# Second up product: two sets of seven half products in chunk pairs 1 to 6, with weight sums added on GpSimd

## The chip, the cores and the metric

The kernel runs on one NeuronCore of a Trainium2 chip. The metric is the device time of one execution in microseconds (us), the median of several runs. The engines are named as in the profile: PE (TensorE, the matmuls), ACT (ScalarE), DVE (VectorE), POOL (GpSimd) and SP (SyncE, which only issues transfers).

## What is computed

Two transformer blocks in a row, on 256 positions of 2048 features in fp32. The change lies in the feed-forward part of the second block (`D_FF_2` is 5632):

```python
def swiglu(h, w_in, w_down):
    gu = h @ w_in
    gate, up = jnp.split(gu, 2, axis=-1)
    return (jax.nn.silu(gate) * up) @ w_down

x = x + swiglu(rmsnorm(x, norm_ffn_g), w_ffn_in, w_ffn_down)
```

`h @ w_in` is the second up product (2048 x 11264 weights), the product with `w_down` the second down product. The rest (the first block, the projections and the two attentions) is the same before and after.

## The kernel before

**fp32 as three products.** A weight block is `KB` = 2 tiles of 128 rows by 512 columns, [128 x 1024] in SBUF. ACT casts it to a rounded `w_hi` (`split_unit` on ACT, L1785), DVE subtracts that from the weights and writes the rest `w_lo` (`split_unit` on DVE, L3315), and PE adds hi x hi, hi x lo and lo x hi into PSUM. `w_hi` and `w_lo` are rings of four (`RING`): ACT may cast unit n only when PE has used unit n-4 (`block_used`), DVE subtracts after the cast (`hi_ready`), and PE starts a unit when its `w_lo` is there (`lo_ready`). ACT, DVE and PE take the units in one order, a tuple written out by hand.

**A chunk pair.** The up product has 11 chunk pairs i = 0 to 10: 512 columns of the gate half (e = 0) and the same 512 of the up half (e = 1), each with 8 weight blocks j. A whole unit `("all", e, j, 0)` multiplies one block by both 128-row halves of `h`: 12 matmuls of 128x512. In pairs 1 to 9 the four blocks (e, j) = (0,0), (0,1), (1,0), (1,1) aren't multiplied as four whole units: seven half products of 6 matmuls each (`T1`, `B11`, `T2`, `T3`, `B21`, `T4`, `B22`, a fast 2 x 2 scheme) give the same sums. `SEVEN` is the order of these 7 half and 12 whole units, and `one_of_seven` (L2465 to L2467) multiplies the halves; L2494 to L2496 are the whole units.

**Where weights come from.** SP loads plain blocks into a ring of four `raw` buffers (`load_unit`), each when the raw unit four back has its `w_lo`. The halves `T1` to `T4` need sums of weight blocks (T1 = B11+B12, T3 = B12+B22, T2 = T1+B22, T4 = T2+B21 by their loads). They are made by DMAs on POOL's queue that add onto SBUF (`t_add`, L1127, `accum_op`), one set in two buffers `t_raw` (in `u_rows` and `a_raw`): `t_open` copies the first terms and adds the second, `t_second` and `t_third` add once more in place, each after the earlier sum's `w_lo` was made. That is 6 DMAs of 512 KB a pair on POOL's queue, and 15 raw loads on SP's.

**Sums of the other operand.** `halves_of_a` makes four sums of halves of `h` on DVE, in pair 0.

**What DVE and ACT do besides.** Within pair i, DVE finishes pair i-1 after its fourth unit: `drain_up` (two subtractions that read PSUM, L3369; two scaled products `ff<-u_rows,rstd,ff` with both tensors in SBUF, L3373) and `lower_plane` (a copy, L3379); later `lower_joined`, `swiglu_side` (L3388), `add_p` and `gate_sums` (PSUM results added up). ACT has `upper_plane`, which waits for `drain_up`, ahead of its cast of the sixth unit, and `copy_p1`, `upper_joined`, `swiglu_side`, `gate_rows`.

**The down product** has two chunk pairs, with two and three sets of halves (`DownGemm.TWO`, `THREE`), whose weight sums come by the same DMAs.

Of the kernel before, what the change touches and what calls it, by code (L numbers as in the profile page):

```python
# [103 lines left out]
class SevenGemm(Gemm):  # L104
# [5 lines left out]
    def __init__(self, *args):  # L110
# [7 lines left out]
        self.raws = [(i, n) for i in range(self.pairs) for n, u in enumerate(self.units(i)) if u[0][0] != "T"]  # L118
        self.dry = self.total - len(self.raws)

    def seven(self, i):
        return self.FIRST <= i <= self.LAST

# [117 lines left out]
def two_blocks(nc, x, c, w_ada, b_ada, g_norm1, w_in, b_gates, g_head_a, rpb, w_out, g_norm2, w_up,  # L241
# [68 lines left out]
    with ctx:  # L310
# [137 lines left out]
        t_raw = [a[:, FT - 4:FT, :].rearrange("p (k a) s -> p k (a s)", k=KB) for a in (u_rows, a_raw)]  # L448
        a_full = u_rows[:, FT - 8:FT - 4, :]
# [260 lines left out]
        UP2_ADDED = 6 * UP2_COPIED  # L710

# [99 lines left out]
        def _(sp):  # L811
# [124 lines left out]
            def load_unit(g, i, n):  # L936
                name, e, j, _ = g.units(i)[n]
                if name[0] == "T":
                    return
# [37 lines left out]
        def _(pool):  # L977
# [180 lines left out]
            for i in range(g_down2.pairs):  # L1158
# [26 lines left out]
        def _(act):  # L1185
# [633 lines left out]
            for i in range(g_up2.pairs):  # L1819
                seven = g_up2.seven(i)  # L1820
                for n in range(len(g_up2.units(i))):
# [4 lines left out]
                    if n == (16 if seven else 11):  # L1826
# [24 lines left out]
            for i in range(g_down2.pairs):  # L1851
                for n in range(len(g_down2.units(i))):
# [46 lines left out]
        def _(pe):  # L1899
# [553 lines left out]
            def one_of_seven(i, n, name):  # L2453
# [15 lines left out]

            def stream_up2():  # L2470
# [3 lines left out]
                for i in range(g.pairs):  # L2474
                    us = g.units(i)
                    for n, (name, e, j, _) in enumerate(us):
# [6 lines left out]
                        if name != "all":  # L2483
                            one_of_seven(i, n, name)
# [1072 lines left out]
```

## Time and profile before

| what | value |
|---|---|
| median of 3 runs | 2558.42 us (2556.92 to 2565.84) |
| profiled execution: its time, its span | 2558.6 us, 2556.8 us |
| PE busy | 2525.5 us, 99% of the span |
| DVE, ACT, POOL busy | 1803.5, 1322.8, 302.9 us |
| bytes moved by DMA | 628.51 MB |

The span runs from the first to the last instruction; the execution's own time has 1.8 us around it. Busy time is the union of an engine's instructions, so that an engine at 99% has next to no gaps between its instructions. The chain that ended last is followed back from the last instruction, and its shares tell which engine's work set the end.

### The profile page before, as it was taken

How to read it: one execution, taken by the hardware profiler on the slowest of the kernel's cores; microseconds unless marked ns; L12 is line 12 of the kernel's file. 1: busy time of each engine (PE TensorE's matmuls, PEld its weight loads, DVE VectorE, ACT ScalarE, POOL GpSimd, SP SyncE). 2: the span in 40 equal slices, each digit the busy share in tenths (PEclk: the TensorE clock that was granted, in tenths of full speed). 3: DMA queues.
4: the chain of work that ended last, by engine and by line, in shares of the span. 5: the costliest groups of instructions: out<-in, count | busy, mean ns of one | idle time of the engine just before them, and what ended most of it. 6: DMA issues, size and time to landing. Idle time of an engine off the chain costs nothing.

```text
span 2556.8 us, 30828 instructions
## 1 busy us (share of the span) xinstructions
PE 2525.5 (99%) x11410; PEld 2054.8 (80%) x11410; DVE 1803.5 (71%) x2052; ACT 1322.8 (52%) x1653; POOL 302.9 (12%) x347
## 2 busy tenths in 40 slices
PE   7999999999999999999999999999999999999998
PEld 3887888878888888888888877888888888888887
DVE  4969889967777776655565678556666777767666
ACT  2453456455555555444554467454555555555454
POOL 0021133100000000000100135002011111101110
PEclk9999999999999999999999999999999999999999
DMA  9979988967888877666577543655789999998985
GB/s 379 413 250 347 309 264 271 347 196 242 279 259 269 264 237 211 196 200 210 189 231 221 179 147 119 194 193 178 230 242 264 266 277 277 269 268 232 298 227 190
DMA packets 389892, 628.51 MB, mean 246 GB/s; under 512 B 122101, under 2 KB 122477, under 8 KB 389261
## 3 DMA queue, kind: packets, MB, share of 16 engines
q1 hardware_dynamic: 344560, 511.25, 60.8%
q0 software_dynamic: 38192, 113.43, 15.9%
q10 hardware_dynamic: 7020, 2.26, 0.6%
q8 instruction: 72, 1.18, 0.2%
q14 instruction: 48, 0.39, 0.0%
HBM read 600.64 MB, written 2.10 MB: 236 GB/s over the span
## 4 chain that ended last, share of the span: by engine, by line
PE 87%; DMA 5%; DVE 4%; ACT 2%; issue 1%; POOL 0%; SPq 0%; ACTq 0%; DVEq 0%
PE gp L1908 20%; PE gp L1910 20%; PE gp L1909 20%; PE gp L2494 4%; PE gp L2495 4%; PE gp L2496 4%; PE gp L2506 2%; PE gp L2507 2%; PE gp L2508 2%; DMA u_rows<-in_w_ffn_in_dram 1%; DMA raw<-in_w_ffn_down_dram 1%; DVE w_lo L2566 1%; DMA raw<-in_w_ffn_in_dram 1%; DVE w_lo L3315 1%; DMA proj<-in_w_ada_dram 1%
## 5 line engine op out<-in xcount | busy, mean ns | idle before, releaser
L2566 DVE TENSOR_TENSOR w_lo<-raw,w_hi 128x1024 fp32r<-128x1024 f32 x612 | 757.0, 1241 | 416.9 <-ACT w_hi L1193 414.8
L1193 ACT CAST w_hi<-raw 128x1024 fp32r<-128x1024 f32 x612 | 640.8, 1051 | 658.0 <-PE gp L1910 539.8
L1908 PE MATMUL gp<-w_hi,h_hi 128*128 128x512 f32 x1932 | 762.8, 395 | 1.3 <-DVE w_lo L2566 1.2
L1910 PE MATMUL gp<-w_hi,h_lo 128*128 128x512 f32 x1932 | 752.6, 390 | 0.0
L1909 PE MATMUL gp<-w_lo,h_hi 128*128 128x512 f32 x1932 | 752.4, 389 | 0.0
L1908 PEld LDWEIGHTS gp<-w_hi,h_hi 128*128 128x128 f32 x1932 | 362.9, 188 | 84.7 <-issue 8.0
L3315 DVE TENSOR_TENSOR w_lo<-raw,w_hi 128x1024 fp32r<-128x1024 f32 x246 | 299.4, 1223 | 179.0 <-ACT w_hi L1785 176.4
L1910 PEld LDWEIGHTS gp<-w_hi,h_lo 128*128 128x128 f32 x1932 | 362.8, 188 | 76.6
L1909 PEld LDWEIGHTS gp<-w_lo,h_hi 128*128 128x128 f32 x1932 | 363.1, 188 | 73.7 <-issue 0.2
L1785 ACT CAST w_hi<-raw 128x1024 fp32r<-128x1024 f32 x246 | 257.5, 1052 | 253.5 <-DMA raw<-in_w_ffn_in_dram 99.0
L2494 PE MATMUL gp<-w_hi,h_hi 128*128 128x512 f32 x560 | 218.4, 390 | 0.4 <-DVE w_lo L3315 0.4
L2496 PE MATMUL gp<-w_hi,h_lo 128*128 128x512 f32 x560 | 217.9, 389 | 0.0
L2495 PE MATMUL gp<-w_lo,h_hi 128*128 128x512 f32 x560 | 217.9, 389 | 0.0
L1014 POOL DMA_DIRECT2D ada_ring<-in_w_ada_dram x128 | 69.1, 540 | 640.5 <-DVE gate L2693 356.6
L1909 PE MATMUL gp<-w_lo,a_hi 128*128 128x512 f32 x352 | 136.9, 389 | 0.0
L1910 PE MATMUL gp<-w_hi,a_lo 128*128 128x512 f32 x352 | 136.9, 389 | 0.0
L1908 PE MATMUL gp<-w_hi,a_hi 128*128 128x512 f32 x352 | 136.9, 389 | 0.0
L2693 DVE SCALAR_TENSOR_TENSOR ada_sum<-ada_ring,c_act,ada_sum 128x1024 f32<-128x1024 f32 x96 | 123.0, 1284 | 6.7 <-DMA ada_ring<-in_w_ada_dram 6.2
L2494 PEld LDWEIGHTS gp<-w_hi,h_hi 128*128 128x128 f32 x560 | 105.1, 188 | 23.9 <-DVE w_lo L3315 1.6
L2496 PEld LDWEIGHTS gp<-w_hi,h_lo 128*128 128x128 f32 x560 | 105.2, 188 | 21.9
L2495 PEld LDWEIGHTS gp<-w_lo,h_hi 128*128 128x128 f32 x560 | 105.1, 188 | 21.5
L2506 PE MATMUL gp<-w_hi,a_hi 128*128 128x512 f32 x292 | 113.8, 390 | 0.9 <-DVE w_lo L3315 0.9
(444 smaller groups left out, 2870.9 us busy)
## 6 DMA issues: line engine op xcount, KB each, us to landing
raw<-in_w_in_dram SPq DMA_DIRECT2D x248, 512.0 KB, 4.5
raw<-in_w_up_dram SPq DMA_DIRECT2D x176, 512.0 KB, 4.5
raw<-in_w_ffn_in_dram SPq DMA_DIRECT2D x167, 512.0 KB, 6.0
ada_ring<-in_w_ada_dram POOLq DMA_DIRECT2D x128, 512.0 KB, 5.7
raw<-in_w_down_dram SPq DMA_DIRECT2D x88, 512.0 KB, 4.3
raw<-in_w_ffn_down_dram SPq DMA_DIRECT2D x83, 512.0 KB, 5.8
proj<-in_w_ada_dram SPq DMA_DIRECT2D x64, 512.0 KB, 8.7
raw<-in_w_out_dram SPq DMA_DIRECT2D x64, 512.0 KB, 5.0
```

The costliest lines, as they stand in the source:

```text
L1193: nc.scalar.copy(w_hi[:, s], raw[:, r]).then_inc(hi_ready, 1)
L1785: nc.scalar.copy(w_hi[:, b % RING], src).then_inc(hi_ready, 1)
L1908: mm(o, hi[:, kt0 + kt, ps], w_hi[:, s, k, :], start=n == 0, stop=False)
L1909: mm(o, hi[:, kt0 + kt, ps], w_lo[:, s, k, :], start=False, stop=False)
L1910: return mm(o, lo[:, kt0 + kt, ps], w_hi[:, s, k, :], start=False, stop=n == g.kts - 1)
L2494: mm(o, h_hi[:, kt, ps], w_hi[:, s, k, :], start=opens, stop=False)
L2495: mm(o, h_hi[:, kt, ps], w_lo[:, s, k, :], start=False, stop=False)
L2496: last = mm(o, h_lo[:, kt, ps], w_hi[:, s, k, :], start=False, stop=closes)
L2506: mm(o, hi, w_hi[:, s, k, :], start=opens, stop=False)
L2566: V.tensor_tensor(w_lo[:, s], raw[:, g.raw_slot(e, j)], w_hi[:, s].bitcast(F32), ALU.subtract).then_inc(lo_ready, 1)
L2693: V.scalar_tensor_tensor(dst, ring, c_act[:, bass.ds(k, 1)], dst, ALU.mult, ALU.add).then_inc(ada_summed, 1)
L3315: V.tensor_tensor(w_lo[:, s], src, w_hi[:, s].bitcast(F32), ALU.subtract).then_inc(lo_ready, 1)
```

## The change

- In chunk pairs 1 to 6 (`two(i)`) the order `TWO` takes the place of `SEVEN`: blocks j = 0 to 3 of both halves go through two sets of seven half products (m = 0 and 1), 14 half and 8 whole units. Pairs 7 to 9 keep one set, pairs 0 and 10 stay whole.
- In these six pairs B11, B12 and B22 of each set are loaded once each on POOL's queue (`b_load`) into buffers of their own; B11 and B22 serve their half products from there (`slotted`). T1, T3 and T2 are added in place on POOL (`merge`, a `tensor_tensor` add of 128x1024 in SBUF); T4 is still made by a DMA that adds (`t_third`). ACT's cast of T1, T2 and T3 waits for the add (`merged`).
- `halves_of_a` runs a second time for the second set, its results in tiles of `a_raw`, `a_hi` and `a_lo` that aren't in use yet; steps 0 to 2 in pair 0, step 3 in pair 1.
- The side work of DVE, ACT and SP moves to other unit numbers (`at(i, plain, one, two)`), `drain_up` and `lower_plane` stay after the fourth unit.
- In the down product, the sums of the second pair are opened after units `E1 + 3` and `E1 + 10` of the first pair, and its third set after unit 2 of the second pair, instead of after the first pair's `T4` units.

```diff
+    TWO = ((half("B11", 0), half("B11", 1)) + whole(0, 4) + (half("T1", 0), half("T1", 1)) + whole(0, 5)
+           + (half("T3", 0), half("T3", 1)) + whole(0, 6) + (half("T2", 0), half("T2", 1))
+           + (half("B21", 0), half("B21", 1)) + whole(0, 7) + (half("T4", 0), half("T4", 1))
+           + whole(1, 4, 5) + (half("B22", 0), half("B22", 1)) + whole(1, 6, 7))
...
+            def merge(i, name, m, other):
+                t = t_of(g_up2, name, m)
+                nc.gpsimd.tensor_tensor(t, t, other, ALU.add).then_inc(merged, 1)
             pool.wait_ge(block_used, g_up2.block0 + 1)
-            for i in range(g_up2.FIRST, g_up2.LAST + 1):
-                if i > g_up2.FIRST:
-                    pool.wait_ge(lo_ready, g_up2.find(i - 1, "T4") + 1)
+            for i in range(g_up2.FIRST, g_up2.LAST_TWO + 1):
+                for m in range(2):
+                    if i > g_up2.FIRST:
+                        pool.wait_ge(lo_ready, g_up2.find(i - 1, "T4", m) + 1)
+                    b_load(i, "B11", m)
+                    b_load(i, "B12", m)
...
+                for m in range(2):
+                    b_landed(i, "B12", m)
+                    pool.wait_ge(lo_ready, g_up2.find(i, "B11", m) + 1)
+                    merge(i, "T1", m, t_of(g_up2, "B12", m))
+                for m in range(2):
+                    b_landed(i, "B22", m)
+                    pool.wait_ge(merged, BRANCH_MERGED + g_up2.added(i, "T1", m))
+                    merge(i, "T3", m, t_of(g_up2, "B22", m))
+                for m in range(2):
+                    pool.wait_ge(lo_ready, g_up2.find(i, "T1", m) + 1)
+                    merge(i, "T2", m, t_of(g_up2, "B22", m))
+                for m in range(2):
+                    t_third(g_up2, i, m)
...
-                    for m in range(2):
-                        pool.wait_ge(lo_ready, g_down2.find(i - 1, "T4", m) + 1)
+                    for m, n in ((0, g_down2.E1[i - 1] + 3), (1, g_down2.E1[i - 1] + 10)):
+                        pool.wait_ge(lo_ready, g_down2.unit(i - 1, n) + 1)
                         t_open(g_down2, i, m)
                     pool.wait_ge(p_added, UP2_ADDED + 8 * i)
+                    pool.wait_ge(lo_ready, g_down2.unit(i, 2) + 1)
...
+                if g is g_up2 and g.two(i) and name in ("T1", "T2", "T3"):
+                    act.wait_ge(merged, BRANCH_MERGED + g.added(i, name, m))
+                    src = t_of(g, name, m)
...
-                    if i and n == (8 if seven else 6):
+                    if i and n == g_up2.at(i, 6, 8, 9):
                         lower_joined(i - 1)
-                    if seven and n in (9, 12, 13):
-                        add_p(i, (9, 12, 13).index(n))
-                    if i and n == (11 if seven else 7):
+                    if seven and n in g_up2.at(i, (), (9, 12, 13), (14, 15, 16)):
+                        add_p(i, g_up2.at(i, (), (9, 12, 13), (14, 15, 16)).index(n))
+                    if i and n == g_up2.at(i, 7, 11, 12):
                         swiglu_side(i - 1)
```

On POOL, one middle chunk pair of the up product; `u_rows` and `a_raw` hold the weight buffers. Before, six DMAs a pair (the first terms of T1 and T3, the second terms, and the adds that make T2 and T4; the third of the last row is the next pair's first):

```order
L1127 DMA u_rows<-in_w_ffn_in_dram 128x2x512
L1127 DMA a_raw<-in_w_ffn_in_dram 128x2x512
L1127 DMA u_rows<-in_w_ffn_in_dram 128x2x512
L1127 DMA a_raw<-in_w_ffn_in_dram 128x2x512
L1127 DMA u_rows<-in_w_ffn_in_dram 128x2x512 x3
```

Now (L1204 is `b_load`, L1213 `merge`, L1175 the DMA that adds):

```order
L1204 DMA u_rows<-in_w_ffn_in_dram 128x2x512
L1204 DMA a_raw<-in_w_ffn_in_dram 128x2x512
L1213 TENSOR_TENSOR u_rows<-u_rows,a_raw 128x1024 x2
L1213 TENSOR_TENSOR a_raw<-a_raw,u_rows 128x1024
L1213 TENSOR_TENSOR a_raw<-a_raw 128x1024
L1213 TENSOR_TENSOR u_rows<-u_rows 128x1024
L1213 TENSOR_TENSOR u_rows<-u_rows,a_raw 128x1024
L1175 DMA u_rows<-in_w_ffn_in_dram 128x2x512 x2
```

The first two rows stand three times ahead of the adds (six loads); the four adding DMAs that made T1, T3 and T2 became six POOL adds, one after the other, and two adding DMAs stand behind them.

On DVE, the start of a middle chunk pair. `w_lo` rows are the units' subtractions, the rows from `u_rows<-gp0` to `ff<-ff` are `drain_up` and `lower_plane`. Before (one half unit, whole units around it):

```order
L3315 TENSOR_TENSOR w_lo<-u_rows,w_hi 128x1024
L3315 TENSOR_TENSOR w_lo<-raw,w_hi 128x1024 x3
L3369 TENSOR_TENSOR u_rows<-gp0,u_rows 128x512
L3369 TENSOR_TENSOR a_raw<-gp0,a_raw 128x512
L3373 SCALAR_TENSOR_TENSOR ff<-u_rows,rstd,ff 128x512
L3373 SCALAR_TENSOR_TENSOR ff<-a_raw,rstd,ff 128x512
L3379 COPY ff<-ff 128x2x512
L3315 TENSOR_TENSOR w_lo<-raw,w_hi 128x1024
```

Now:

```order
L3411 TENSOR_TENSOR w_lo<-u_rows,w_hi 128x1024 x2
L3411 TENSOR_TENSOR w_lo<-raw,w_hi 128x1024
L3411 TENSOR_TENSOR w_lo<-u_rows,w_hi 128x1024
L3472 TENSOR_TENSOR u_rows<-gp0,u_rows 128x512
L3472 TENSOR_TENSOR a_raw<-gp0,a_raw 128x512
L3476 SCALAR_TENSOR_TENSOR ff<-u_rows,rstd,ff 128x512
L3476 SCALAR_TENSOR_TENSOR ff<-a_raw,rstd,ff 128x512
L3482 COPY ff<-ff 128x2x512
L3411 TENSOR_TENSOR w_lo<-u_rows,w_hi 128x1024
```

The four units ahead of `drain_up` are now B11, B11, one whole, T1 (three halves in place of two, and B11 in front), and the unit right behind it is the second set's T1.

## Rows read from the trace of the kernel before

**Rows 1.** The page: span, busy time (share, instructions), shares of the chain

```profile
span 2556.8 us, 30828 instructions
PE 2525.5 (99%) x11410; PEld 2054.8 (80%) x11410; DVE 1803.5 (71%) x2052; ACT 1322.8 (52%) x1653; POOL 302.9 (12%) x347
PE 87%; DMA 5%; DVE 4%; ACT 2%; issue 1%; POOL 0%; SPq 0%; ACTq 0%; DVEq 0%
```

**Rows 2.** Busy by stretch: pairs 1 to 9 of the up product, then the down product

```profile
core 0: us, PE busy (x) PEld busy (x) DVE busy (x) ACT busy (x) POOL busy (x), PEclk, DMA share, GB/s
...
1890.00:2270.00 380.00, 379.58 (x1671) 313.09 (x1670) 279.62 (x287) 218.12 (x225) 54.79 (x53) 1.00 0.93 271
...
2314.00:2557.00 243.00, 234.01 (x1030) 192.79 (x1028) 157.59 (x164) 120.90 (x129) 28.43 (x27) 0.99 0.80 239
```

**Rows 3.** PE's waits, 1890 to 2270 and 2270 to 2557 (total, times, longest)

```profile
PE gp L2494 <- DVE w_lo L3315: 0.4, 2, 0.3
...
PE gp L2506 <- DVE w_lo L3315: 0.9, 1, 0.9
```

**Rows 4.** Timeline of PE (start, duration): a whole unit's start, a half's, the next

```profile
1991.35 0.39 PE L2494 MATMUL gp<-w_hi,h_hi 128*128 128x512 f32 x1
...
1994.07 0.39 PE L2465 MATMUL gp<-w_hi,h_hi 128*128 128x512 f32 x1
...
1995.43 0.39 PE L2494 MATMUL gp<-w_hi,h_hi 128*128 128x512 f32 x1
```

**Rows 5.** Timeline of DVE, two subtractions in a row; then the start of a pair

```profile
2001.12 2.35 DVE L3315 TENSOR_TENSOR w_lo<-raw,w_hi 128x1024 fp32r<-128x1024 f32 x2
...
2019.91 0.69 DVE L3369 TENSOR_TENSOR u_rows<-gp,u_rows 128x512 f32<-128x512 f32 x1
2020.51 0.68 DVE L3369 TENSOR_TENSOR a_raw<-gp,a_raw 128x512 f32<-128x512 f32 x1
2021.23 0.75 DVE L3373 SCALAR_TENSOR_TENSOR ff<-u_rows,rstd,ff 128x512 f32<-128x512 f32 x1
2021.90 0.74 DVE L3373 SCALAR_TENSOR_TENSOR ff<-a_raw,rstd,ff 128x512 f32<-128x512 f32 x1
2022.74 0.69 DVE L3379 COPY ff<-ff 128x1024 uint16<-128x1024 uint16 x1
2023.35 1.22 DVE L3315 TENSOR_TENSOR w_lo<-raw,w_hi 128x1024 fp32r<-128x1024 f32 x1
```

**Rows 6.** Timeline of POOL and DVE: POOL adds beside DVE work, three places

```profile
1760.11 2.55 POOL L1119 TENSOR_TENSOR gates<-gates 128x512 f32<-128x512 f32 x2 [6.89 <-DVE gates L3290]
...
1760.54 1.28 DVE L2675 TENSOR_TENSOR m_lo<-tp,m_hi 128x512 fp32r<-128x512 f32 x2
...
1737.90 3.54 POOL L1119 TENSOR_TENSOR gates<-gates 128x512 f32<-128x512 f32 x2 [8.68 <-DVE gates L3290]
...
1738.33 1.94 DVE L2566 TENSOR_TENSOR w_lo<-raw,w_hi 128x1024 fp32r<-128x1024 f32 x1
1740.99 1.53 DVE L2566 TENSOR_TENSOR w_lo<-raw,w_hi 128x1024 fp32r<-128x1024 f32 x1 [0.72 <-ACT w_hi L1193]
...
1537.39 0.87 POOL L1109 TENSOR_TENSOR tmp<-tmp 128x383 f32<-128x383 f32 x1 [29.38 <-DVE tmp L3230]
```

**Rows 7.** A T4 add: its issue on POOL, ACT's cast of its result; DMA issues

```profile
1984.77 1.19 POOL L1127 DMA_DIRECT2D u_rows<-in_w_ffn_in_dram  x1 [11.13 <-DVE w_lo L3315]
...
1994.29 1.05 ACT L1785 CAST w_hi<-u_rows 128x1024 fp32r<-128x1024 f32 x1 [2.72 <-DMA u_rows<-in_w_ffn_in_dram]
1995.24 1.05 ACT L1817 CAST a_hi<-a_raw 128x1024 fp32r<-128x1024 f32 x1
...
u_rows<-in_w_ffn_in_dram POOLq DMA_DIRECT2D x36, 512.0 KB, 7.9
...
gate<-in_w_ffn_down_dram POOLq DMA_DIRECT2D x12, 512.0 KB, 9.6
```

**Rows 8.** Busy and granted clock around the one stretch at the lower clock

```profile
60.00:64.00 4.00, 3.32 (x24) 2.52 (x20) 1.36 (x3) 2.62 (x5) 0.00 (x0) 1.00 1.06 422
64.00:70.80 6.80, 6.17 (x16) 4.85 (x16) 5.63 (x7) 4.92 (x7) 0.00 (x0) 0.50 1.02 417
```

More of the change, by code:

```diff
@@ L117, in __init__ @@
         self.starts, self.total = starts, starts[-1] - starts[0]
-        self.raws = [(i, n) for i in range(self.pairs) for n, u in enumerate(self.units(i)) if u[0][0] != "T"]
+        self.raws = [(i, n) for i in range(self.pairs) for n, u in enumerate(self.units(i)) if not self.slotted(i, u[0])]
         self.dry = self.total - len(self.raws)
@@ L177, with two, sets, units @@
              + whole(1, 2, 3) + (half("B22"),) + whole(1, 4, 5, 6, 7))
+    TWO = ((half("B11", 0), half("B11", 1)) + whole(0, 4) + (half("T1", 0), half("T1", 1)) + whole(0, 5)
+           + (half("T3", 0), half("T3", 1)) + whole(0, 6) + (half("T2", 0), half("T2", 1))
+           + (half("B21", 0), half("B21", 1)) + whole(0, 7) + (half("T4", 0), half("T4", 1))
+           + whole(1, 4, 5) + (half("B22", 0), half("B22", 1)) + whole(1, 6, 7))
+    def two(self, i):
+        return self.FIRST <= i <= self.LAST_TWO
+    def sets(self, i):
+        return 2 if self.two(i) else 1
+    def units(self, i):
+        return self.TWO if self.two(i) else super().units(i)
+    def slotted(self, i, name):
+        return name[0] == "T" or self.two(i) and name in ("B11", "B22")
+    def at(self, i, plain, one, two):
+        return two if self.two(i) else one if self.seven(i) else plain
+    def landed(self, i, name, m):
+        k = i - self.FIRST
+        return {"B11": (2 * m, 32 * k + 16), "T4": (2 * m, 32 * k + 32), "B12": (2 * m + 1, 16 * k + 16),
+                "B22": (4 + m, 16 * k + 16)}[name]
+    def added(self, i, name, m):
+        return 6 * (i - self.FIRST) + {"T1": 1, "T3": 3, "T2": 5}[name] + m
 class DownGemm(SevenGemm):
@@ L1776, in split_unit @@
                 (name, _, _, m), b = g.units(i)[n], g.unit(i, n)
-                if name[0] == "T":
+                if g is g_up2 and g.two(i) and name in ("T1", "T2", "T3"):
+                    act.wait_ge(merged, BRANCH_MERGED + g.added(i, name, m))
+                    src = t_of(g, name, m)
+                elif g is g_up2 and g.two(i) and g.slotted(i, name):
+                    q, landed = g.landed(i, name, m)
+                    act.wait_ge(t_landed[q], landed)
+                    src = t_of(g, name, m)
+                elif name[0] == "T":
                     act.wait_ge(t_landed[2 * m + (name == "T3")], g.t_count(i, name, t_base(g, name, m)))
@@ L1789, in copy_p1 @@
                     act.wait_ge(p_added, 6 * (i - g_up2.FIRST))
-                act.wait_ge(block_used, g_up2.find(i, "B11") + 1)
+                act.wait_ge(block_used, g_up2.last(i, "B11") + 1)
                 nc.scalar.copy(p1_copy, tp[:, 1, :]).then_inc(p_copied, 1)
@@ L2457, in one_of_seven @@
                 if name == "T1":
-                    pe.wait_ge(s_parts, 3)
-                    if m:
+                    pe.wait_ge(s_parts, 3 + 2 * d)
+                    if m and d == 0:
                         pe.wait_ge(p_added, 6 * m)
-                if name == "B11" and m:
+                if name == "B11" and m and d == 0:
                     pe.wait_ge(p_copied, m)
                 for k in range(KB):
-                    hi, lo = seven_lhs(name, k)
-                    mm(o, hi, w_hi[:, s, k, :], start=g_up2.opens(name, 0) and k == 0, stop=False)
+                    hi, lo = seven_lhs(name, d, k)
+                    mm(o, hi, w_hi[:, s, k, :], start=g_up2.opens(name, d) and k == 0, stop=False)
                     mm(o, hi, w_lo[:, s, k, :], start=False, stop=False)
-                    last = mm(o, lo, w_hi[:, s, k, :], start=False, stop=g_up2.closes(name, 0, i) and k == KB - 1)
+                    last = mm(o, lo, w_hi[:, s, k, :], start=False, stop=g_up2.closes(name, d, i) and k == KB - 1)
                 last.then_inc(block_used, 1)
@@ L2475, in stream_up2 @@
                     us = g.units(i)
[L2476 removed]
+                    for n, (name, e, j, d) in enumerate(us):
                         b = g.unit(i, n)
@@ L3399, in _ @@
                     if i == 0 and 8 <= n < 11:
-                        halves_of_a(n - 8)
+                        halves_of_a(0, n - 8)
                     if i == 0 and n == 13:
-                        halves_of_a(3)
+                        halves_of_a(0, 3)
+                    if i == 0 and n in (11, 12, 14):
+                        halves_of_a(1, (11, 12, 14).index(n))
+                    if i == 1 and n == 1:
+                        halves_of_a(1, 3)
                     if i and n == 3:
```

96 lines of the change are left out of this document (68 added, 28 removed).

## The prediction

> **What bounds the kernel now.** I read the page first: PE is busy for 2525.5 of 2556.8 us, and 87% of the chain that ended last is PE's [rows 1]. Then the stretch that changes: in pairs 1 to 9 PE is busy for 379.58 of 380 us, at the full clock, while DVE has 279.6, so about a quarter of its time free, and POOL 54.8 [rows 2]. PE's list of waits for that stretch holds 0.4 us, for the down product 0.9 us [rows 3]. So PE is the bound; a matmul saved is time saved, as long as nobody makes PE wait, and there is at most a microsecond or two to win beside the matmuls. The price of a matmul is its spacing: a whole unit starts at 1991.35 and the next unit at 1994.07, 2.72 us for 12; the half takes 1.36 for 6 [rows 4]; that is 0.227 us each.
>
> **What is saved.** A pair had 7 half and 12 whole units, 7 x 1.36 + 12 x 2.72 = 42.16 us. It will have 14 and 8: 40.80. That is 1.36 us a pair, 36 matmuls in six pairs, **8.2 us**. More than that and the 1.3 us of waits can't be won: 2558.6 - 9.5 = 2549.1 at best, 0.4%.
>
> **What DVE has to do in a pair.** 22 subtractions in place of 19. Two in a row take 2.35 [rows 5], so 1.13 each: 24.9 us. `swiglu_side` is one more of the kind, 1.1; `drain_up` and `lower_plane` are 3.4 us (2019.91 to 2023.35), of which the two scaled products 0.67 each; `add_p` and `gate_sums` are six of the 0.60 kind. Some 34 us of 40.8. That alone would fit.
>
> **What the POOL adds cost, and whom.** Two adds of 128x512 took 2.55 us while DVE worked from PSUM (1760.11), and 3.54 when a subtraction fell between them (1737.90) [rows 6]. The subtraction that started at 1738.33 took 1.94 in place of 1.22, and the next one, at 1740.99, 1.53. The extra is what the other had left to run: the first add would have ended about 1739.2, the subtraction ran from about 1739.05 to 1740.27, the second add from there to 1741.4, and the third waited for that. So a POOL add and a DVE instruction with both inputs in SBUF don't run together; whoever came first finishes, and the two take turns. DVE work that reads PSUM isn't touched (1760.54: two in 1.28, as in rows 5). An add of 128x1024 isn't in the trace. From 0.87 us for 383 elements and 1.27 for 512 [rows 6] it lies between twice the larger, 2.5, and the slope through both, 2.9; below, the rate of the smaller gives 2.3. I take 2.5, twice the nearest row. The Trainium skill, GPSIMD Engine Reference, section 3.1, gives 4497 ns for 2048 elements of such an add; half of that is an estimate of 2.25 us, with which the forecast below would come out some 5 us lower.
>
> This makes a budget by itself: 22 subtractions, `swiglu_side` and the two scaled products need 24.9 + 1.1 + 1.3 = 27.3 us of SBUF pairs, six adds 15.0: 42.3 us in a pair that PE could do in 40.8 and did in 42.16. Packed without a gap the gain is already gone. And it can't be packed, as the order shows.
>
> **The walk through the start of a pair** (0 is where PE starts it; PE's times by 1.36 and 2.72). The cast of a unit waits for the unit four back. B11 of set 0 is cast when B22 of set 0 of the pair before is used, at -6.8, and its `w_lo` is there at -4.3. From then POOL's queue has T1, T1, T3, T3, T2, T2 in a row.
> - T1 of set 0 is added from -4.2 to -1.7. DVE's second B11 subtraction, ready at -4.1, waits, runs to -0.7, and that of the whole unit follows to 0.4. T1 of set 1 is added from 0.3 to 2.8.
> - The last unit of the pair before ends at 0, T1 of set 0 is cast by 1.3, but its subtraction waits for the add: 2.6 to 3.8. The next add (T3) takes 3.7 to 6.2. The two subtractions of `drain_up` from PSUM run beside it; the first scaled product waits until 6.0, then a T3 add until 9.1, the second product until 9.7, the T2 add until 12.0.
> - Only now come T1 of set 1's subtraction, to 13.1, and if the `lower_plane` copy had to wait as well, to 13.7. PE is through B11, B11, whole, T1 at 6.8. It waits **6.3 to 6.9 us**; I take 6.6.
>
> Without the turns the same chain would be 1.3 + 1.2 + 3.4 + 1.2 = 7.1, a wait of 0.3. Queued behind DVE's wait are all later subtractions, and behind ACT's `upper_plane`, which needs the scaled products, the casts of the sixth unit and on; T3 of set 0 then costs PE some 0.3 more. No row shows whether that copy (one input, all SBUF) takes turns with POOL. The Trainium skill, SBUF — State Buffer, section Who interferes with whom, says that copies in VectorE's two-port modes contend with GpSimd too; by that rule the wait is 6.9 and the forecast 2 us higher, without it 6.3 and 2 us lower.
>
> **T4.** It still comes by a DMA, issued when T2's `w_lo` is there. In the shifted walk that is at about 21.6. The DMA lands 7.9 us after its issue in the middle of 36, and 9.5 in the one shown, on which ACT waited 2.7 [rows 7]; cast and subtraction add 2.4: 32.0 to 33.6. PE, 6.9 us late, is at T4 at about 31.7; set 1's T4 follows by the same path, 1.8 later and behind the first on the queue. Wait 0.3 to 2.5 in all; fewer transfers a pair (10 on SP's queue and 8 on POOL's, 18 for 21) speak for the lower half: 1.2.
>
> **The clock.** After a stretch in which PE was busy for 3.32 of 4 us, it ran 6.8 us at the lower level (1.2 GHz, share 0.50), 16 matmuls where 30 would fit [rows 8]: 3.2 us lost. PE's waits in the stretches of rows 3 don't come near 6.6 us, so they show no case of it. I expect the level to fall in each; part of the stretch falls in the wait itself, and what PE loses then is partly taken off its wait at T4. Between 0 and 3.2, I take 1.7.
>
> **Edits that I cost at nothing.** The second `halves_of_a` is at most two subtractions' worth and four small ones, some 5 us once, in pair 0 and 1, where a whole unit gives DVE 2.72 us for 1.13 of subtraction; uncovered it would be those 5 us. SP's raw ring has ten loads a pair for 22 units, so each is asked for earlier than before; its transposes go behind the load of unit 12, and only `upper_joined` and `lower_joined` follow them. POOL's loads of B11, B12 and B22 are issued at the earlier T4 and B22, 7 us or more ahead of their use. In the down product the second pair's first two sets open later, but behind unit `E1 + 10` the first pair still has ten whole units and the second pair starts with eight, 49 us, for two DMAs of 9.6 us in a row [rows 7]; the third set opens about where the second pair starts and has some 27 us for the same 19. Uncovered: one landing, 10 us; and the other way they leave the loads that made PE wait 0.9 us alone, a gain of up to 1.
>
> **The sum.** -1.36 + 6.6 + 0.3 + 1.2 + 1.7 = +8.4 us a pair, six pairs: +50.6. On the profiled execution's 2558.6 that is 2609.2; the median is 0.2 lower: **2609**.
>
> **Rivals.**
> - *The clock stays up.* Same walk without 1.7: +40, 2599. For it: the other engines work on in the wait; against it: rows 8.
> - *The turns are milder.* If the scaled products don't take turns (both tensors in SBUF, but no row shows this form beside POOL), DVE loses one add less at each, PE waits some 4.8 in place of 6.6 and later units share it; without a clock loss -1.36 + 6.2 = 4.8 a pair, +29, 2588; less, if adds start earlier.
> - *The adds are hidden*, the case on the other side: they fall into DVE's free quarter and its PSUM work. It decides at two points: T1 of set 1 must be split by 6.8, and T4's DMA issued by 14 and landed by 22. Then the 8.2 us are won: 2550. The free 26% of DVE [rows 2] speaks for it, the 3.54 of rows 6 against it.
> - *Only T4 is late.* Hidden adds, but T4's DMA is issued at 13.7 and 16.0 and lands 8 to 9.5 later: T1 0.3 and T4 2.0 a pair against 1.36: +6, 2564.
> - That the change doesn't do what it says is out: the order of PE holds 36 matmuls fewer.
>
> **Chances.** Forecast 0.48; clock stays 0.22; milder turns 0.12; only T4 0.09; hidden 0.08; dearer than any of these 0.01. The upper end takes an add of 2.9 (a wait of 9.2), T3's 0.8, T4 and the clock at 1.7 each: -1.36 + 9.2 + 0.8 + 1.7 + 1.7 = 12, +72; with T4 at 2.5 and the clock at 3.2 as well it would be +86; I stop between, at 2640. The lower end, 2576, takes in most of the milder turns and leaves out the two hidden cases. About what a measurement of this kernel can tell from no change is 0.5%, 12.8 us: 2545.6 to 2571.2. Faster 0.01, the same 0.16 (hidden and only T4), slower 0.83.
>
> **What would show it.** PE's waits in pairs 1 to 6 on `w_lo`, 6 to 7 us at T1 of set 1, six times; POOL adds of 2.4 us stretched to 3.5, and subtractions and scaled products of 2 to 3 us; the clock's share at 0.5 behind each wait; pairs 7 to 9 unchanged at 42.2. Wrong if the adds stay near 2.5 with subtractions at 1.22 beside them, if PE's wait stands at T4 alone, or if the down product moves by over 2 us.

## The result, and the profile after

The median after the change is 2607.74 us (4 runs, 2605.42 to 2610.24) against 2558.33 us before (4 runs by now): ratio 1.0196, 95% interval 1.0183 to 1.0208. The forecast was 2609. The profiled execution took 2605.42 us, its span 2603.7, 46.9 more than before [rows 1]. It was the shortest of the four, so what follows accounts for 46.9 of the 49.4 us between the medians.

Where the 46.9 us came from, read off the start of each pair in PE's timeline: pairs 1 to 6 took 303.0 us in all, against 254.5 before (+48.5); pairs 7 to 9 took 0.95 more; the stretch from the down product's start to the end took 240.5 in place of 242.0 (-1.5); and pair 1 began 1.1 us earlier, at 1889.0 in place of 1890.2. That last term is put down to scatter: in the other runs pair 1 began anywhere from 1887.8 to 1890.4.

The page, the lines that answer to rows 1 (span; busy time; chain):

```profile
span 2603.7 us, 30868 instructions
...
PE 2534.1 (97%) x11374; PEld 2055.3 (79%) x11374; DVE 1881.1 (72%) x2076; ACT 1340.4 (51%) x1672; POOL 418.5 (16%) x395
...
PE 84%; DVE 6%; DMA 5%; issue 2%; ACT 2%; SPq 0%; POOL 0%; DVEq 0%; ACTq 0%
```

PE has the 36 matmuls fewer, and yet DVE's share of the chain rose from 4 to 6%. Busy time by stretch, pairs 1 to 6, then pairs 7 to 9, then the down product (answers to rows 2):

```profile
core 0: us, PE busy (x) PEld busy (x) DVE busy (x) ACT busy (x) POOL busy (x), PEclk, DMA share, GB/s
1889.00:2192.00 303.00, 263.70 (x1081) 211.00 (x1080) 258.69 (x209) 162.75 (x168) 150.25 (x82) 0.93 0.64 194
2192.00:2319.50 127.50, 127.16 (x560) 104.65 (x559) 94.84 (x97) 73.00 (x75) 18.17 (x18) 1.00 0.92 270
2363.20:2603.70 240.50, 232.55 (x1026) 192.27 (x1025) 157.64 (x163) 120.88 (x129) 28.35 (x27) 0.99 0.82 241
```

In pairs 1 to 6 PE now idles 39 us and runs at a mean clock of 0.93. DVE counts as busy for 258.7 us, 43 a pair, but much of that is waiting inside its instructions, as the timeline below shows (206.8 in the run with memsets for the adds, further down). PE's waits in that stretch (answers to rows 3):

```profile
PE tp L2561 <- DVE w_lo L3411: 36.5, 7, 6.4
PE gp L2561 <- DVE w_lo L3411: 1.8, 3, 1.0
PE gp L2590 <- DVE w_lo L3411: 1.0, 6, 0.2
```

The first row is T1 of set 1: 6.4 us in each of pairs 2 to 6, 4.4 in pair 1 (and 0.3 at T1 of set 0 there). The second is T4 of set 1 in three pairs, the third the unit behind it. Below, a wait is given by how much more than the usual 0.227 us lies between the starts of two matmuls, which comes out some 0.16 longer than the idle time listed here.

Pair 4 starts on PE at 2039.41. Its timelines of PE, POOL and DVE (start, duration, engine, line, what; in brackets the idle time before and its releaser) answer to rows 4 to 6:

```profile
2045.99 0.39 PE L2563 MATMUL tp<-w_hi,s_ops 128*128 128x512 f32 x1
2052.73 0.79 PE L2561 MATMUL tp<-w_hi,a_hi 128*128 128x512 f32 x1 [6.36 <-DVE w_lo L3411]
2053.32 0.63 PE L2562 MATMUL tp<-w_lo,a_hi 128*128 128x512 f32 x1
2053.75 0.63 PE L2563 MATMUL tp<-w_hi,a_lo 128*128 128x512 f32 x1
```

```profile
2035.34 6.79 POOL L1213 TENSOR_TENSOR u_rows<-u_rows,a_raw 128x1024 f32<-128x1024 f32 x2 [4.77 <-DVE w_lo L3411]
2042.10 3.38 POOL L1213 TENSOR_TENSOR a_raw<-a_raw,u_rows 128x1024 f32<-128x1024 f32 x1
2045.44 2.79 POOL L1213 TENSOR_TENSOR a_raw<-a_raw 128x1024 f32<-128x1024 f32 x1
2048.20 2.79 POOL L1213 TENSOR_TENSOR u_rows<-u_rows 128x1024 f32<-128x1024 f32 x1
2052.76 3.28 POOL L1213 TENSOR_TENSOR u_rows<-u_rows,a_raw 128x1024 f32<-128x1024 f32 x1 [1.77 <-DVE w_lo L3411]
```

```profile
2038.03 1.84 DVE L3411 TENSOR_TENSOR w_lo<-raw,w_hi 128x1024 fp32r<-128x1024 f32 x1 [1.50 <-ACT w_hi L1878]
2040.75 2.47 DVE L3411 TENSOR_TENSOR w_lo<-u_rows,w_hi 128x1024 fp32r<-128x1024 f32 x1 [0.88 <-ACT w_hi L1878]
2043.14 0.68 DVE L3472 TENSOR_TENSOR u_rows<-gp,u_rows 128x512 f32<-128x512 f32 x1
2043.74 0.68 DVE L3472 TENSOR_TENSOR a_raw<-gp,a_raw 128x512 f32<-128x512 f32 x1
2044.46 1.58 DVE L3476 SCALAR_TENSOR_TENSOR ff<-u_rows,rstd,ff 128x512 f32<-128x512 f32 x1
2045.95 2.83 DVE L3476 SCALAR_TENSOR_TENSOR ff<-a_raw,rstd,ff 128x512 f32<-128x512 f32 x1
2048.89 2.66 DVE L3482 COPY ff<-ff 128x1024 uint16<-128x1024 uint16 x1
2051.47 1.21 DVE L3411 TENSOR_TENSOR w_lo<-u_rows,w_hi 128x1024 fp32r<-128x1024 f32 x1
```

Read the two engines together. The rows fit if each instruction's row starts when its queue reaches it and its duration holds the time that it is kept waiting; an add that nobody keeps waiting takes 2.38 us, as pair 1 shows below. The scaled product that starts at 2045.95 is kept until the add of 2045.44 is over at 2048.23; the add that starts at 2048.20 is kept until that product is over at about 2048.7; the copy of 2048.89 is kept until that add is over at 2050.99; only then comes T1 of set 1's subtraction (2051.47 to 2052.68), and PE starts it at 2052.73. The two subtractions that read PSUM (2043.14, 2043.74) take 0.68 beside an add, as before.

An add that came first was not delayed: in pair 1 it took 2.38 us, and the subtraction that started during it took 2.13 in place of 1.22. In the same pair the scaled products read PSUM (they finish pair 0, which is whole), so they wait for nobody, 0.70 us each beside the add of 1893.76:

```profile
1883.59 2.38 POOL L1213 TENSOR_TENSOR u_rows<-u_rows,a_raw 128x1024 f32<-128x1024 f32 x1 [31.40 <-DVE w_lo L3411]
...
1884.93 2.13 DVE L3411 TENSOR_TENSOR w_lo<-u_rows,w_hi 128x1024 fp32r<-128x1024 f32 x1 [1.50 <-ACT w_hi L1878]
...
1893.76 3.37 POOL L1213 TENSOR_TENSOR a_raw<-a_raw 128x1024 f32<-128x1024 f32 x1
...
1894.80 1.40 DVE L3476 SCALAR_TENSOR_TENSOR ff<-gp,rstd,ff 128x512 f32<-128x512 f32 x2
```

The clock around the wait of pair 4, in the manner of rows 8 (columns as in the stretches above):

```profile
2046.00:2050.00 4.00, 0.37 (x2) 0.00 (x0) 3.90 (x3) 1.13 (x2) 4.00 (x2) 1.00 0.00 0
2050.00:2056.80 6.80, 4.07 (x10) 3.20 (x11) 6.80 (x4) 4.29 (x5) 4.27 (x2) 0.50 0.51 127
```

Each of the six pairs has such a stretch at the lower level (1.2 GHz, share 0.50), 6.8 us long in five of them, which begins inside the wait. PE then spaces its matmuls by 0.43: 56 of them in the six pairs, and six more, the first behind each wait, by 0.59.

### The profile page after: what moved, and what is told of

It is laid out like the page before. It is cut to its first block, busy times and chain, and to the rows that moved or that the text cites. A ratio compares the mean times of both kernels' runs of the same rounds, so it can differ in the third digit from the quotient of the medians.

```text
span 2603.7 us, 30868 instructions
## 1 busy us (share of the span) xinstructions
PE 2534.1 (97%) x11374; PEld 2055.3 (79%) x11374; DVE 1881.1 (72%) x2076; ACT 1340.4 (51%) x1672; POOL 418.5 (16%) x395
## 4 chain that ended last, share of the span: by engine, by line
PE 84%; DVE 6%; DMA 5%; issue 2%; ACT 2%; SPq 0%; POOL 0%; DVEq 0%; ACTq 0%
PE gp L2004 20%; PE gp L2006 20%; PE gp L2005 20%; PE gp L2590 3%; PE gp L2591 3%; PE gp L2592 3%; PE gp L2603 3%; PE gp L2604 3%; PE gp L2602 3%; DMA u_rows<-in_w_ffn_in_dram 2%; DVE w_lo L3411 2%; ACT w_hi L1878 1%; DVE ff L3476 1%; DMA proj<-in_w_ada_dram 1%; DVE w_lo L2662 1%
## 5 line engine op out<-in xcount | busy, mean ns | idle before, releaser
L1279 ACT CAST w_hi<-raw 128x1024 fp32r<-128x1024 f32 x612 | 639.5, 1050 | 658.3 <-PE gp L2006 534.4
L2004 PE MATMUL gp<-w_hi,h_hi 128*128 128x512 f32 x1932 | 762.8, 395 | 2.0 <-DVE w_lo L2662 1.9
L2006 PE MATMUL gp<-w_hi,h_lo 128*128 128x512 f32 x1932 | 752.6, 390 | 0.0
L2005 PE MATMUL gp<-w_lo,h_hi 128*128 128x512 f32 x1932 | 752.1, 389 | 0.0
L2004 PEld LDWEIGHTS gp<-w_hi,h_hi 128*128 128x128 f32 x1932 | 362.7, 188 | 86.3 <-issue 9.5
L2006 PEld LDWEIGHTS gp<-w_hi,h_lo 128*128 128x128 f32 x1932 | 362.6, 188 | 76.5
L2005 PEld LDWEIGHTS gp<-w_lo,h_hi 128*128 128x128 f32 x1932 | 362.9, 188 | 73.6 <-issue 0.2
L1878 ACT CAST w_hi<-raw 128x1024 fp32r<-128x1024 f32 x216 | 225.4, 1049 | 210.6 <-PE gp L2592 67.3
L2590 PE MATMUL gp<-w_hi,h_hi 128*128 128x512 f32 x464 | 184.3, 397 | 1.3 <-DVE w_lo L3411 1.2
L2591 PE MATMUL gp<-w_lo,h_hi 128*128 128x512 f32 x464 | 182.8, 394 | 0.0
L2592 PE MATMUL gp<-w_hi,h_lo 128*128 128x512 f32 x464 | 182.6, 394 | 0.0
L2005 PE MATMUL gp<-w_lo,a_hi 128*128 128x512 f32 x352 | 136.9, 389 | 0.0
L2006 PE MATMUL gp<-w_hi,a_lo 128*128 128x512 f32 x352 | 136.9, 389 | 0.0
L2603 PE MATMUL gp<-w_lo,a_hi 128*128 128x512 f32 x292 | 113.6, 389 | 0.0
L2604 PE MATMUL gp<-w_hi,a_lo 128*128 128x512 f32 x292 | 113.6, 389 | 0.0
L3411 DVE TENSOR_TENSOR w_lo<-u_rows,w_hi 128x1024 fp32r<-128x1024 f32 x63 | 88.5, 1405 | 33.8 <-ACT w_hi L1878 32.5
```

The source lines that it names most:

```text
L1279: nc.scalar.copy(w_hi[:, s], raw[:, r]).then_inc(hi_ready, 1)
L1878: nc.scalar.copy(w_hi[:, b % RING], src).then_inc(hi_ready, 1)
L2004: mm(o, hi[:, kt0 + kt, ps], w_hi[:, s, k, :], start=n == 0, stop=False)
L2005: mm(o, hi[:, kt0 + kt, ps], w_lo[:, s, k, :], start=False, stop=False)
L2006: return mm(o, lo[:, kt0 + kt, ps], w_hi[:, s, k, :], start=False, stop=n == g.kts - 1)
L2590: mm(o, h_hi[:, kt, ps], w_hi[:, s, k, :], start=opens, stop=False)
```

## The experiments

Each is the changed kernel with one edit, but for the last. The theory is the prediction's: a POOL add and a DVE instruction with its inputs in SBUF take turns, so DVE comes late to T1 of set 1; PE's wait lets the clock fall; T4 of set 1 is late by its transfer. Ratios are against the kernel before, run on the same chip.

| run | edit | median us | ratio, 95% interval |
|---|---|---|---|
| after | the change | 2607.74 | 1.0196 (1.0183 to 1.0208) |
| tiny_adds | adds of 8 elements | 2558.52 | 1.0002 (0.9992 to 1.0012) |
| writes | memsets for adds | 2556.92 | 0.9997 (0.9988 to 1.0007) |
| copies | copies for adds | 2565.54 | 1.0033 (1.0020 to 1.0045) |
| dve_adds | adds on DVE | 2574.08 | 1.0070 (1.0053 to 1.0087) |
| drain_late | drain two units later | 2608.96 | 1.0205 (1.0187 to 1.0223) |
| warm_pe | PE kept busy in the wait | 2602.29 | 1.0177 (1.0160 to 1.0194) |
| three_pairs | two sets in pairs 1 to 3 | 2582.34 | 1.0093 (1.0077 to 1.0110) |
| down_only | before, down product's part alone | 2556.13 | 0.9994 (0.9984 to 1.0003) |

**Are the adds the cause at all?**

```diff
-                nc.gpsimd.tensor_tensor(t, t, other, ALU.add).then_inc(merged, 1)
+                nc.gpsimd.tensor_tensor(t[:, :, 0:4], t[:, :, 0:4], other[:, :, 0:4], ALU.add).then_inc(merged, 1)
```

> The changed kernel, but each of the six POOL adds of a pair works on 8 elements of a partition in place of 1024, so nearly all of the adding of the weight sums is left out; waits, order, loads and DMAs stay. Theory (the adds take turns with DVE's subtractions and scaled products): PE's wait at T1 of set 1 falls from 6.5 us to 0.3 or less, subtractions beside the adds go back to 1.22 us, the scaled products to 0.75, the copy to 0.7; the clock stays at 1.00 in pairs 2 to 6; what is left is the wait on the T4 transfer, up to 2.5 us a pair. -1.36 + 0.3 + 0 to 2.5 = -1 to +1.5 a pair: 2551 to 2568. Rival (the order of units, the place of the drain, or POOL's queue is the cause): the wait at T1 of set 1 stays near 6.5 and the time near 2608.

Measured: no difference from the kernel before. DVE's groups in pairs 1 to 6 (line, engine, operation, tile, count, busy us, mean ns, idle before), first of the changed kernel, then of this one:

```profile
L3411 DVE TENSOR_TENSOR w_lo<-a_raw,w_hi 128x1024 fp32r<-128x1024 f32 x18 | 34.4, 1938 | 0.0
L3482 DVE COPY ff<-ff 128x1024 uint16<-128x1024 uint16 x6 | 14.6, 2440 | 0.6
...
L3476 DVE SCALAR_TENSOR_TENSOR ff<-u_rows,rstd,ff 128x512 f32<-128x512 f32 x5 | 7.9, 1575 | 0.2
```

```profile
L3411 DVE TENSOR_TENSOR w_lo<-a_raw,w_hi 128x1024 fp32r<-128x1024 f32 x18 | 22.0, 1220 | 0.1
...
L3482 DVE COPY ff<-ff 128x1024 uint16<-128x1024 uint16 x6 | 4.2, 695 | 0.6
...
L3476 DVE SCALAR_TENSOR_TENSOR ff<-u_rows,rstd,ff 128x512 f32<-128x512 f32 x5 | 3.8, 752 | 0.2
```

All three are back at the durations of rows 5, PE waits 0.4 at T1 of set 1, and the clock stays at 1.00 there. So nearly the whole cost hangs on the adds; the rival, that the order or the queue is the cause, falls. The run also tells that the 8.2 us of matmuls can't be had in this order even with adds that cost nothing: pairs 1 to 6 took 254.8 us, before 254.5. Of the 1.36 saved a pair, 0.4 goes at T1 of set 1, 0.3 to 1.0 at T4 of set 1, 0.3 at the unit behind it, and the rest in pieces of 0.1.

**Is it POOL's time, or its reads?**

```diff
-                nc.gpsimd.tensor_tensor(t, t, other, ALU.add).then_inc(merged, 1)
+                link(nc.gpsimd.memset(t, 0.0))
+                link(nc.gpsimd.memset(t, 0.0))
+                nc.gpsimd.memset(t[:, 0, :], 0.0).then_inc(merged, 1)
```

> The changed kernel, but each POOL add is replaced by memsets of zeros into the same buffer, two of 128x1024 and a half one, so POOL stays occupied about as long (some 2.3 us by my reckoning from other memsets of the trace) and reads no SBUF; the weight sums are left out (zeros). It separates two ways in which a POOL add can delay PE. Theory (the adds' two SBUF reads take turns with DVE): without reads no turns, PE's wait at T1 of set 1 falls to about 0.3, the T4 wait of 1 to 2.5 us remains, 2556 to 2570. Rival (POOL's adds are simply late, six in a row on one queue, and ACT's casts wait for them): the wait stays at 5 us or more, 2600 to 2610.

Measured: as fast as the tiny adds. POOL was busy for 125.8 us of the six pairs, and yet a subtraction and a scaled product beside its memsets took 1.23 and 0.75:

```profile
2014.00 0.96 POOL L1213 MEMSET u_rows<- 128x1024 f32 x1
2015.02 0.96 POOL L1214 MEMSET u_rows<- 128x1024 f32 x1
...
2014.24 1.23 DVE L3413 TENSOR_TENSOR w_lo<-raw,w_hi 128x1024 fp32r<-128x1024 f32 x1 [1.50 <-ACT w_hi L1880]
...
2019.42 0.75 DVE L3478 SCALAR_TENSOR_TENSOR ff<-u_rows,rstd,ff 128x512 f32<-128x512 f32 x1
```

A POOL that is occupied for 2.5 us in place of each add (2.38 undisturbed) and then releases the same casts costs nothing; the rival "the adds are late by themselves" falls. What the memsets leave out is POOL's reading of SBUF, so that is what takes turns with DVE.

**Is one read enough?**

```diff
-                nc.gpsimd.tensor_tensor(t, t, other, ALU.add).then_inc(merged, 1)
+                nc.gpsimd.tensor_copy(t, other).then_inc(merged, 1)
```

> The changed kernel, but each POOL add is a copy of its second input onto the buffer, so POOL reads one tensor of SBUF in place of two (the weight sums are left out, the first terms are dropped). The adds that read cost PE 6.5 us a pair and writes alone nothing; this tells whether one SBUF input is enough for the turns. Theory (any SBUF read of POOL takes turns with DVE's instructions that have both inputs in SBUF): subtractions and scaled products beside the copies are stretched by what is left of a copy; a copy of 128x1024 isn't in any trace so far, and is put between a memset's 0.95 us and an add's 2.4: PE's wait at T1 of set 1 would be 0.4 to 6.5 us, for 1.2 us some 1 us, and the time 2558 to 2605, with subtractions above 1.5 us in every pair. Rival (it takes two inputs on both sides): subtractions stay at 1.22, scaled products at 0.75, and the time is that of the memsets, 2555 to 2562.

Measured: 2565.54, in the theory's range, which was wide, and above the rival's; the durations decide. POOL's copy took 1.04 alone and up to 2.04 beside a subtraction, and the subtractions beside it were stretched too:

```profile
2018.79 2.04 POOL L1213 COPY a_raw<-u_rows 128x1024 f32<-128x1024 f32 x1
2020.77 1.04 POOL L1213 COPY a_raw<-a_raw 128x1024 f32<-128x1024 f32 x1
...
2018.45 1.48 DVE L3411 TENSOR_TENSOR w_lo<-raw,w_hi 128x1024 fp32r<-128x1024 f32 x1 [1.49 <-ACT w_hi L1878]
2021.16 1.73 DVE L3411 TENSOR_TENSOR w_lo<-u_rows,w_hi 128x1024 fp32r<-128x1024 f32 x1 [1.24 <-ACT w_hi L1878]
```

One input of POOL in SBUF is enough. It cost less because a copy holds DVE for 1.0 us at most in place of 2.4, and because five of the six were over before the scaled products, which stayed at 0.75: PE waited 0.9 at T1 of set 1 and 0.7 at the unit behind it.

**Who should add?** The six adds stand in DVE's own order.

```diff
...
+            ADDS = {0: (("T1", 0),), 1: (("T1", 1),), 2: (("T3", 0),), 4: (("T3", 1),), 5: (("T2", 0), ("T2", 1))}
...
+                V.tensor_tensor(t, t, t_of(g_up2, "B12" if name == "T1" else "B22", m), ALU.add).then_inc(merged, 1)
...
```

> The changed kernel, with the six adds of a pair made by DVE in place of POOL, each where its inputs are there and before it is needed (about 1.13 us each by the subtraction's rate). Theory (two engines that want SBUF pairs take turns, and POOL's add holds the place twice as long as DVE's): DVE has 22 + 6 of such instructions, no turns with POOL; PE's waits are about 0.3 at T1 of set 1, 0.8 and 0.6 further on, and 1.4 to 2.4 at T4; the clock stays at 1.00. Some 15 to 21 us above the kernel before, 2573 to 2580. Rival (it is DVE's filled time that hurts, whoever adds): as long as the changed kernel or longer, 2605 or more.

Measured: as the theory has it. PE waited 0.4 at T1 of set 1, 0.8 and 0.5 further on, 0.8 to 2.3 at T4, and the clock stayed up (columns as in the stretches above):

```profile
1889.60:2157.40 267.80, 253.44 (x1081) 200.45 (x1080) 242.55 (x243) 162.88 (x168) 41.74 (x47) 1.00 0.75 220
```

DVE had 242.6 us of work in 267.8 and delayed PE less than in the changed kernel, where it has six instructions a pair fewer. So the fullness of DVE costs 16 us here, and it is not what costs 49; giving part of its work to an engine that blocks it is.

**Is it the drain's place?**

```diff
...
-                    if i and n == 3:
+                    if i and n == g_up2.at(i, 3, 3, 5):
...
```

> The changed kernel, with drain_up and lower_plane moved from behind the fourth unit of a pair to behind the sixth in pairs 1 to 6 (the side work that follows them moved on by one or two units), so they no longer stand ahead of T1 of set 1 on DVE. Theory (the sum of the turns is what costs, not the place of the drain): T1 of set 1 waits 0.3, but the wait moves to the sixth unit (some 1.8 us) and T3 of set 0 (some 4.7), and the time stays, 2598 to 2612. Rival (the place of the drain ahead of T1 of set 1 is the cause): most of the 6.5 us a pair goes, about 2565 to 2572.

Measured: 2608.96, the same. PE's timeline, the three waits of pair 4:

```profile
2045.88 0.50 PE L2561 MATMUL tp<-w_hi,a_hi 128*128 128x512 f32 x1 [0.25 <-DVE w_lo L3411]
2049.20 0.50 PE L2590 MATMUL gp<-w_hi,h_hi 128*128 128x512 f32 x1 [1.66 <-DVE w_lo L3411]
2056.70 0.80 PE L2561 MATMUL tp<-w_hi,s_ops 128*128 128x512 f32 x1 [4.48 <-DVE w_lo L3411]
```

They are T1 of set 1, the unit behind it, and T3 of set 0, by spacing 0.4, 1.8 and 4.6. The wait moved to where the expectation put it and nearly kept its size, 6.9 us for 6.5: it is the sum of the turns that costs, not one bad neighbour.

**What does the clock cost?**

```diff
+                        if g.two(i) and (name, d) == ("T1", 1):
+                            spare = h_hi[:, 0:KB, :].rearrange("p k s -> p (k s)")
+                            for _ in range(26):
+                                mm(tp[:, 2, :], h_hi[:, 2, 0:P], spare, start=True, stop=True)
```

> The changed kernel, with 26 extra matmuls of 128x512 on PE in the wait ahead of T1 of set 1 in pairs 1 to 6 (5.9 us at 0.227; their result is overwritten). Theory (the lower clock behind the wait costs 1.9 us a pair): the granted clock stays at 1.00 in the pairs, and 11.5 us of slow matmuls go; a part comes back as a longer wait at T4, whose transfer doesn't land earlier: 6 to 10 us less than the changed kernel, 2597 to 2602. Rival (PE waits for DVE and the transfers anyhow, so the slow matmuls cost nothing): 2608.

Measured: 2602.29, 5.4 us less than the changed kernel, just under the least that was expected; in the profiled executions the six pairs took 299.4 us in place of 303.0, 3.6 less. With PE busy, the granted clock stayed up in pairs 1 to 5, and 8 matmuls in place of 56 were spaced by 0.43. PE's waits in the six pairs (`tp`: what the dummy matmuls left of the wait at T1 of set 1, 0.6 in each of pairs 2 to 6, and T1 of set 0 in pair 1; `gp`: T4 of set 1):

```profile
PE gp L2561 <- DVE w_lo L3415: 6.8, 6, 2.9
PE tp L2561 <- DVE w_lo L3415: 3.2, 6, 0.6
```

So the slow matmuls were worth 12 us on PE and only 4 to 5 at the end. Most of the rest came back as longer waits on T4 of set 1: by spacing 0.5 to 1.4 in pairs 1 to 5 and 3.0 in pair 6, behind which the clock fell for 3.4 us, 7.8 in all where the changed kernel had 2.6. T3 of set 0, without a wait in the changed kernel, had one of 0.2 to 0.3 in five pairs.

**Is every pair the same?**

```diff
-    FIRST, LAST, LAST_TWO = 1, 9, 6
+    FIRST, LAST, LAST_TWO = 1, 9, 3
```

> The changed kernel with two sets in pairs 1 to 3 alone (pairs 4 to 9 with one set as before). If the cost is the same in every pair (8.1 us for each of the six), three of them cost 24 to 26 us in the up product and with the down product's gain of about 1.5 us: 2580 to 2584. If the cost belonged to the first or the last of them (the switch from or to a pair with one set, the second halves_of_a), it would be near nothing or near the whole: 2562 or 2605.

Measured: 2582.34. The three pairs took 48.8, 50.9 and 51.5 us, pairs 4 to 9 42.2 each. The cost is one of each pair; the second `halves_of_a` and the switch back to one set cost nothing that shows.

**The down product's part alone**, put into the kernel before:

```diff
-                    for m in range(2):
-                        pool.wait_ge(lo_ready, g_down2.find(i - 1, "T4", m) + 1)
+                    for m, n in ((0, g_down2.E1[i - 1] + 3), (1, g_down2.E1[i - 1] + 10)):
+                        pool.wait_ge(lo_ready, g_down2.unit(i - 1, n) + 1)
                         t_open(g_down2, i, m)
                     pool.wait_ge(p_added, UP2_ADDED + 8 * i)
+                    pool.wait_ge(lo_ready, g_down2.unit(i, 2) + 1)
```

> The kernel before with the last part of the change alone: the down product's sums for the second pair open later. Theory: the one wait of 0.9 us there goes and no new one comes, -1 to -1.5 us, 2556.5 to 2558, which no measurement of this kernel tells from no change; the trace shows the stretch from the start of the down product to the end 1 to 1.5 us shorter. Rival (the later opening makes the second pair's first sets late, which the changed kernel hid in its other shifts): longer by one landing, up to 10 us, 2568.

Measured: 2556.13, whose interval takes in no change. In the trace the down product took 240.5 us in place of 242.0, and PE's list of waits for it is empty:

```profile
2315.00:2555.50 240.50, 232.62 (x1026) 192.12 (x1025) 157.59 (x163) 120.88 (x129) 28.42 (x27) 0.99 0.82 241
```

It is the only part of the change that may be worth keeping, and its 1.5 us are within what these runs can tell from nothing. Nor is the gain in every trace: in the run with three pairs, which has the same edit, the down product took 242.9 us, with one wait of 1.5 on `w_lo`.

## Why the prediction was right, step by step

- **PE as the bound, and 1.36 us saved a pair.** Right: 36 matmuls fewer, at the same spacing.
- **The turns.** Right in kind and nearly in size. The walk had T1 of set 1's subtraction done 13.1 to 13.7 us after PE's start of the pair; in pair 4 it was 13.3. PE's wait was to be 6.6 and was 6.5 in pairs 2 to 6 (4.6 in pair 1: 6.2 on average). Some errors cancelled: an add takes 2.4 us when nobody is in its way, not 2.5; the first add waited for DVE's second subtraction of the B11 units, where the walk had it the other way round; and the copy, left open, took its turn (2.66 us for 0.69).
- **The copy, by the page.** The Trainium skill, SBUF — State Buffer, section Who interferes with whom, has VectorE's copies in two-port modes contend with GpSimd; the trace agrees for this 16-bit copy (2.66 us beside an add, 0.69 without), though no row names the mode that it runs in. The same section has a VectorE instruction with two SBUF inputs contend with GpSimd instructions that read SBUF and not with those that only write; these runs agree with both halves (subtractions of 1.73 and 2.00 us beside POOL's copies, 1.23 beside its memsets).
- **The add's price, by the page.** The Trainium skill, GPSIMD Engine Reference, section 3.1, gave an estimate of 2.25 us; the undisturbed 2.38 lies between it and the 2.5 that was taken.
- **The rival "milder turns"** put the wait at 4.8 if the scaled products took no turns. They do (1.58 and 2.83 us). Pair 1, where they read PSUM, comes near what the rival priced, 4.6 us, though it differs in more than that: its first add starts 1.4 us earlier, and DVE has a subtraction of `halves_of_a` there.
- **T3 of set 0, 0.3.** Not there: PE was late enough itself that T3 was ready. With the clock kept up the term is there (0.2 to 0.3 in five pairs).
- **T4, 1.2 a pair.** Too much: 0.4 on average (0.6, 0.6 and 1.1 in pairs 3, 4 and 6), and 0.3 at the unit behind it, which the sum had not named. It is T4 of set 1, as one sees on ACT and POOL (in pair 4 set 0's add landed 5.9 us after its issue and cost PE nothing):

```profile
2063.94 1.21 POOL L1175 DMA_DIRECT2D u_rows<-in_w_ffn_in_dram  x1 [0.95 <-DVE w_lo L3411]
...
2072.13 1.05 ACT L1878 CAST w_hi<-u_rows 128x1024 fp32r<-128x1024 f32 x1 [3.43 <-DMA u_rows<-in_w_ffn_in_dram]
...
2074.49 0.50 PE L2561 MATMUL gp<-w_hi,h_hi 128*128 128x512 f32 x1 [0.48 <-DVE w_lo L3411]
```

  The transfer was ready 8.2 us after its issue, within the 7.9 to 9.5 of rows 7. PE came later than in the walk, by its slow matmuls. The prediction said that the clock's loss would partly come off the wait at T4; the kept-busy PE shows just that: with the clock up, T4 of set 1 waits 1.3 a pair on average, 0.4 with the slow matmuls.
- **The clock, 1.7 a pair.** The slow matmuls were 56 x 0.20 + 6 x 0.36 = 13.4 us, 2.2 a pair, a little over the term.
- **The sum.** +8.4 a pair was forecast. Measured against 42.16: -1.36 + 6.2 + 0.7 + 2.2, and 0.6 in small pieces that the sum didn't have (0.1 at the restart behind each wait, 0.4 at T1 of set 0 in pair 1) = 8.3. Six pairs came to +48.5 against the 254.5 of before, which itself held 1.5 us of small waits. That the total came out within 1.3 us of 2609 is partly luck: T1 and T3 were put 0.7 a pair too high and T4 0.5, the clock 0.5 too low, and the small pieces were not in the sum.
- **Edits at nothing.** Right for `halves_of_a`, SP's ring and the loads. Pairs 7 to 9 were to be unchanged and took 0.95 us more, in waits of 0.3 and 0.4 in pairs 7 and 9, at a place where the kernel before had one of 0.4 in pair 2; the down product gave 1.5 where "up to 1" was allowed, and nothing in the run with three pairs. Two counts were off without an effect: behind unit `E1 + 10` nine whole units follow, not ten (46 us for 49), and before the change three adding DMAs, not four, made T1, T3 and T2.
- **The rivals on the other side.** "Hidden" was put at 2550, "only T4 late" at 2564. The tiny adds are that case made real, and gave 2558.5: the prices were off by 8 and 6 us, since the small waits at T1, at T4 and behind it together make up 1.6 us a pair, where the one had nothing and the other 2.3.

## What to carry to other kernels

Before work is given to GpSimd beside a busy VectorE, count the instructions on both that read SBUF: what matters is not GpSimd's free time but that a 2.4 us add stops every VectorE instruction with both inputs in SBUF, and here even a 16-bit copy. If VectorE itself does the add in 1.2 us, that is cheaper (here +16 us in place of +49). GpSimd work that only writes ran beside VectorE here, but for one memset a pair beside a copy, and VectorE work that reads PSUM ran beside GpSimd's adds. And 0.3% fewer matmuls are worth something only where each of the units that now come sooner already has its operand with time to spare.

## What the runs showed of the hardware beyond that

- **A copy of VectorE can hold up a GpSimd write.** In the run with memsets, one memset of 128x512 in each pair took 1.05 to 1.07 (0.96 in pair 1) in place of 0.53; VectorE's 16-bit copy ran from 2020.93 to 2021.62 beside it. The subtractions around it, with two fp32 inputs, didn't do that to any memset. By the Trainium skill, SBUF — State Buffer, section Who interferes with whom, a copy of VectorE in a two-port mode takes the ports that it shares with GpSimd whole; the trace agrees.

```profile
2021.03 1.07 POOL L1215 MEMSET a_raw<- 128x512 f32 x1
...
2020.93 0.69 DVE L3484 COPY ff<-ff 128x1024 uint16<-128x1024 uint16 x1
```

- **The clock.** In the chunk pairs of these runs the lower level (share 0.50) came within or right behind every idle wait of 4.6 and 6.5 us and right behind the one of 3.0 us, and it did not come with the 2.3 us at T4 in pair 6 of the run with the adds on DVE. What decides between them wasn't tried.
- **Left open:** why T4 of set 1 is later in pair 6 than in the other pairs in nearly every variant (1.0 to 3.0 us by spacing). The transfer itself takes longer there: with PE kept busy 10.2 us from its issue to ACT's cast, 8.0 to 8.6 in the pairs before. What slows it isn't shown.
